# The residual's way back into SBUF in a two-layer hybrid trunk: loaded in halves by ACT's queue, partial sums added in halves by GpSimd's

**Trace summary.** The page is one execution under the profiler, slowest core; times in us unless marked ns, Lnnn a source line. Parts: engine busy times, 40 slices in busy tenths (PEclk is TensorE's granted clock), DMA queues, the critical chain, the costliest instruction groups (busy, mean ns, idle before and its releaser), DMA issues.

```text
span 1914.2 us, 37507 instructions
## 1 busy us (share of the span) xinstructions
PE 1835.3 (96%) x14824; PEld 1810.9 (95%) x14824; DVE 1510.2 (79%) x2321; ACT 1066.4 (56%) x1539; POOL 291.9 (15%) x372
## 2 busy tenths in 40 slices
PE   6999998999999999979999999979999999999896
PEld 6999998998999999979999999979999999999896
DVE  7889976768589799758689798857785897988575
ACT  6656655445456565545466565634544665656353
POOL 0011011340110110202110101113202101011022
PEclk9999999999999999989999999989999999999898
DMA  5656679522345765884355766883223656659641
GB/s 168 155 152 180 149 192 268 155 80 67 117 138 144 182 173 154 231 193 143 125 141 137 197 162 155 240 206 109 78 89 111 166 149 184 165 154 259 163 136 46
DMA packets 80545, 297.16 MB, mean 155 GB/s; under 512 B 9136, under 2 KB 11472, under 8 KB 79104
## 3 DMA queue, kind: packets, MB, share of 16 engines
q1 hardware_dynamic: 52576, 184.87, 30.5%
q0 software_dynamic: 27808, 110.03, 26.6%
HBM read 267.00 MB, written 25.74 MB: 153 GB/s over the span
## 4 chain that ended last, share of the span: by engine, by line
PE 78%; DMA 11%; DVE 7%; issue 3%; ACT 1%; POOL 0%; DVEq 0%; SPq 0%; POOLq 0%; ACTq 0%
PE main L751 19%; PE main L717 18%; PE main L756 10%; PE main L913 8%; PE aux L751 7%; DMA w_lo<-weights_dram 4%; DMA x<-d_part 4%; PE aux L913 4%; PE aux L756 4%; PE aux L1015 2%; DMA x<-x_spill 2%; PE main L806 2%; PE aux L717 1%; PE aux L963 1%; DVE w_lo L1676 1%
## 5 line engine op out<-in xcount | busy, mean ns | idle before, releaser
L751 PE MATMUL main<-part_hi,w_hi 128*128 128x260 f32 x1296 | 330.1, 285 | 10.2 <-DVE tmp L1835 6.4
L751 PE MATMUL main<-part_lo,w_hi 128*128 128x260 f32 x1296 | 327.5, 284 | 0.0
L751 PEld LDWEIGHTS main<-part_hi,w_hi 128*128 128x128 f32 x1296 | 245.9, 190 | 13.5 <-DVE tmp L1835 8.4
L756 PE MATMUL main<-part_hi,w_lo 128*128 128x260 f32 x1296 | 218.0, 286 | 39.0 <-DMA w_lo<-weights_dram 39.0
L751 PEld LDWEIGHTS main<-part_lo,w_hi 128*128 128x128 f32 x1296 | 245.7, 190 | 0.0
L1153 ACT ACTIVATE w_hi<-tau 128x1024 fp32r<-128x1024 f32 x104 | 110.3, 1060 | 217.0 <-PE main L756 192.4
L756 PEld LDWEIGHTS main<-part_hi,w_lo 128*128 128x128 f32 x1296 | 182.7, 191 | 40.9 <-DMA w_lo<-weights_dram 40.9
L621 POOL DMA_DIRECT2D w_lo<-weights_dram x104 | 92.4, 889 | 813.2 <-ACT w_lo L1141 813.2
L717 PE MATMUL main<-part_hi,w_hi 128*128 128x260 f32 x944 | 192.7, 285 | 2.0 <-DVE tmp L1719 2.0
L751 PE MATMUL main<-sig,w_hi 128*128 128x260 f32 x1280 | 187.2, 290 | 4.5 <-issue 4.5
L717 PE MATMUL main<-part_hi,w_lo 128*128 128x260 f32 x944 | 190.0, 283 | 0.0
(11 more groups left out here) (326 smaller groups left out, 4542.9 us busy)
## 6 DMA issues: line engine op xcount, KB each, us to landing
raw<-weights_dram SPq DMA_DIRECT2D x344, 512.0 KB, 3.7
w_lo<-weights_dram POOLq DMA_DIRECT2D x104, 512.0 KB, 6.4
d_part<-tmp POOLq DMA_DIRECT2D x64, 260.0 KB, 5.2
x<-d_part POOLq DMA_DIRECT2D x8, 2080.0 KB, 16.7
x_spill<-x POOLq DMA_DIRECT2D x6, 1040.0 KB, 4.7
x<-x_spill POOLq DMA_DIRECT2D x3, 2080.0 KB, 12.2
x<-x_in_dram SPq DMA_DIRECT2D x4, 520.0 KB, 6.9
x<-tmp POOLq DMA_DIRECT2D x4, 520.0 KB, 3.7
```

What stands on the lines that cost most here:

```text
L751: pe.matmul(ps, hi_w[:, w], xx(k), start=(start and k == 0 and b == 0), stop=False, skip_group_check=True)
L756: last = pe.matmul(ps, lo_w[:, k * P:(k + 1) * P], hi_x(k), start=False, stop=(stop and k == KH - 1), skip_group_check=True)
```

**Old kernel.**

| | before |
|---|---|
| time, median of 3 | 1915.42 us (1915.09 to 1916.64) |
| the profiled execution: its own time, its span | 1915.94 us, 1914.2 us |
| TensorE (PE) busy | 1835.3 us, 96% |
| VectorE (DVE) busy | 1510.2 us, 79% |
| ScalarE (ACT) busy | 1066.4 us, 56% |
| GpSimd (POOL) busy | 291.9 us, 15% |
| queue q1 (hardware), share of 16 engines | 184.87 MB, 30.5% |
| queue q0 (software, GpSimd's), share of 16 engines | 110.03 MB, 26.6% |
| chain that ended last | PE 78%, DMA 11%, DVE 7%, issue 3% |
| of the chain: DMA w_lo<-weights, x<-d_part, x<-x_spill | 4%, 4%, 2% |

**Task.**

```python
def swiglu(x, wg, wu, wd):
    return (jax.nn.silu(x @ wg) * (x @ wu)) @ wd
...
x = x + 0.5 * swiglu(rms_norm(x, n_ffn1[i]), w_ffn1_gate[i], w_ffn1_up[i], w_ffn1_down[i])
mix, v, new_buf, hT = hybrid_mix(rms_norm(x, n_mix[i]), ...)
x = x + mix
x = x + 0.5 * swiglu(rms_norm(x, n_ffn2[i]), w_ffn2_gate[i], w_ffn2_up[i], w_ffn2_down[i])
gate = jax.nn.sigmoid(rms_norm(x, n_ple[i]) @ w_ple_gate[i])
x = x + gate * (p @ w_ple_proj[i])
```

**Patch.** ACT's queue issues the plain load, in two halves of four tiles each, when it comes to tile 3 of the last chunk. GpSimd issues the first add in two halves, at tiles 6 and 7, and both halves of the second add at tile 8; a half add waits for the transfer before it on the same half alone, and VectorE waits for each half where it first needs it. Beside this, the sums of h on VectorE (sums_raw, three dependent operations) are cut in two: the first stays where it was, the other two come after c22 and lo12 of the next tile.

```diff
-        reload_s = sem("reload_s")
+        brought = [sem(f"brought{q}") for q in range(2)]
+        reload_s = [sem(f"reload_s{q}") for q in range(2)]
...
-                pool.wait_ge(reload_s, 48 * (2 * l + 1))
+                for q in range(2):
+                    pool.wait_ge(reload_s[q], 32 * (2 * l + 1))
...
+            def add(f, c, q):
+
+                h = slice(q * KH, (q + 1) * KH)
+                if c:
+                    pool.wait_ge(reload_s[q], 32 * f + 16)
+                else:
+                    pool.wait_ge(brought[q], 16 * (f + 1))
+                pool.dma_start(x[:, h, :], d_part[c, :, h, :], accum_op=ALU.add,
+                               max_dma_last_dim=8 * TOK).then_inc(reload_s[q], 16)
...
-                        if c == DOWN_CHUNKS and t == 5:
-                            pool.wait_ge(unit, n + 2 * DOWN_PAIRS)
-                            pool.dma_start(x[:, :, :], x_spill if f else x_in).then_inc(reload_s, 16)
                         if c == DOWN_CHUNKS and t == 6:
                             for b in range(4):
                                 pool.wait_ge(d_out[b], 16 * sent_by(f, b))
-                            pool.wait_ge(reload_s, 48 * f + 16)
-                            pool.dma_start(x[:, :, :], d_part[0], accum_op=ALU.add,
-                                           max_dma_last_dim=8 * TOK).then_inc(reload_s, 16)
+                            add(f, 0, 0)
                         if c == DOWN_CHUNKS and t == 7:
-                            pool.wait_ge(reload_s, 48 * f + 32)
-                            pool.dma_start(x[:, :, :], d_part[1], accum_op=ALU.add,
-                                           max_dma_last_dim=8 * TOK).then_inc(reload_s, 16)
+                            add(f, 0, 1)
+                        if c == DOWN_CHUNKS and t == 8:
+                            add(f, 1, 0)
+                            add(f, 1, 1)
...
                         act.wait_ge(unit, n + 2 * g)
+                        if last and g == DOWN_PAIRS:
+                            for q in range(2):
+                                half = slice(q * KH, (q + 1) * KH)
+                                act.dma_start(x[:, half, :], (x_spill if f else x_in)[:, half, :]).then_inc(brought[q], 16)
...
-                a, b = (0, 2) if c == 0 else (2, 0)
+                a = 0 if c == 0 else 2
                 to = sum_raw(i)
                 dve.tensor_tensor(to[:, 0:2, :], ...).then_inc(sh_raw, 1)
+
+            def sums_raw2(f, c, i):
+
+                at = 3 * sums_of(f, c, i) - 3
+                v = sum_raw(KH - 1) if c == 0 and i == 0 else four(tmp[:, 2:4, :])
+                a, b = (0, 2) if c == 0 else (2, 0)
+                to = sum_raw(i)
                 dve.wait_ge(sh_raw, at + 1)
...
                             sums_raw(f, c, k // 2)
+                            dve.wait_ge(sh_raw, 3 * sums_of(f, c, k // 2) - 2)
+
+                    def tile_sums2(t):
+                        k = whole - tiles + t
+                        if not last and t >= pairs and k % 2:
+                            sums_raw2(f, c, k // 2)
                         if first and t == 2:
                             sums_raw(f, c, 0)
+                            sums_raw2(f, c, 0)
...
                         tile_sums(g - 1)
                         c22(g)
                         lo12(n + 2 * g + 2, S + g + 1)
+                        tile_sums2(g - 1)
                         lo_b(n + 2 * g + 2, S + g + 1)
...
                         hidden(t)
                         tile_sums(t)
+                        tile_sums2(t)
                         h_lo(t)
...
-                        dve.wait_ge(reload_s, 48 * (f + 1))
                         for j in range(XT):
+                            if j % KH == 0:
+                                dve.wait_ge(reload_s[j // KH], 32 * (f + 1))
                             dve.wait_ge(unit, d + j + 1)
```

**Estimate beforehand.** TensorE's waits for w_lo behind whole adds in GpSimd's queue, in the four last chunks, were taken as the bound. 49 at stake less 4 waits less 1 sharing gives 44 us: 1915.4 - 44 = about 1871 us, range 1857 to 1892.

**After the run.** Change in run time: -2.4%.

| | before | after |
|---|---|---|
| time, median of 4 | 1915.32 us | 1869.83 us (1869.25 to 1871.13) |
| ratio to before, 95% interval | | 0.9762 [0.9745, 0.9779] |
| span of the profiled execution | 1914.2 us | 1868.2 us |
| queue q0 (GpSimd's), MB moved | 110.03 | 101.51 |
| queue q10 (ACT's), MB moved | none | 8.52 |

The account below looks back on a forecast made before the run.

Parts of the forecast that it names:

- What was at stake: Last chunks of the four FFNs: 37.3 us of TensorE idle time plus 12 us of lower clock, about 49 us.
- Half an add ahead of each of the last two w_lo, and w_lo just in time: GpSimd's queue, last chunks: half of a 15 to 19 us add ahead; w_lo lands about when wanted.
- The late second adds: Last chunks: the other whole part follows the last w_lo, needed at x's first tiles only some 20 us later.
- The load on ACT's queue: Last chunks: plain reload starts some 8 us sooner, first add skips a 2 us wait; sharing and issue cost perhaps 1 us.
- The waits left: TensorE's remaining waits for w_lo in the last chunks: 1 us in each FFN, 4 us in all.
- The sums of h on VectorE: Reordered sums of h move short VectorE work; counted as nothing.
- The strongest case against: Third-queue reload slows mid-chunk weight loads, late adds delay first x tile: 12 us per FFN back, about 1919 us; no separate chance.

**Why the time came out at 1870 us.**

**The main cause.** In the last chunk of each FFN TensorE waited for w_lo transfers (512 KB each, one for every tile, which TensorE needs for one product of that tile) that lay behind whole adds of the residual in GpSimd's queue. The change puts one half add ahead of each of the last two w_lo transfers and the whole second add behind the last one. These two transfers landed after 6.8 to 8.9 us instead of 14.9 to 17.7. The waits for w_lo in the four last chunks fell from 37.3 to 7.6 us, the granted clock around them rose from means of 0.90 to 0.95 (70 us windows) to 1.00, and these chunks took 43.5 us less. With the load on ACT's queue but whole adds in their old places the kernel took 1917.05 us, no less than before, with 38 us of those waits. With the second add behind the last w_lo, but both halves of the first issued together, it took 1891.11 us with 20 us of waits. With the load back on GpSimd's queue and the adds as changed it took 1862.34 us with 0.4 us of waits. So the new places of the adds carry the gain, all but the 1 to 2 us of the reordered sums below: about 24 us came with the second add behind the last w_lo (the sums included), and 21 us more with the first add in two places. The move of the load to ACT's queue carries none of it.

The w_lo that the kernel before issued at 831.45 us, 0.8 us behind a whole add, took 17.75 us to land, against 6.4 us in the median. On such a queue the Trainium skill, "DMA: Bandwidth & Descriptors", section "Two DMAs through the same engine are not ordered", states that within one queue of one DMA engine descriptors start in order. The traces agree, with those 17.75 us.

Point by point:

- **What was at stake: right.** The prediction took 37 us of idle time and 12 us of lower clock, 49 us in all. The kernel with hardly a wait left (load on GpSimd's queue, half adds) spent 398.6 us in the four last chunks, taken from the down products that close the middle chunk to the first of the last one. The kernel before spent 449.4 us there, 50.8 us more. The share of the clock, 12 us, was 13.8 us in the changed kernel.
- **Half an add ahead of each of the last two w_lo, and w_lo just in time: right.** Neither of the two was waited for after the change. With both halves of the first add ahead of the last w_lo but one, that one landed after 11.7 to 12.9 us and came late in every FFN.
- **The late second adds: right.** They were forecast to be wanted some 20 us later and to land in time; when VectorE took up the residual's first tile it waited 2.46 us for TensorE, as before the change, and for no add.
- **The load on ACT's queue: the step that failed.** It was counted as a help: the load to start some 8 us sooner, and the first add 2 us sooner in each FFN, for 1 us in all of shared engines and issue time. In the second FFN the load started only 2.8 us sooner (47.5 us after the down products that close the middle chunk, instead of 50.3). There the first add followed the w_lo before it by 2.3 us instead of 3.5; what it waited for last was now the last send of a partial sum to DRAM (d_part), which took 11.3 us to land beside the load, against 5.3 us in the median. The cost was 7.5 us: beside the load one w_lo in each FFN took 10.4 to 10.7 us to land, and TensorE waited 1.8 to 2.0 us for it. With the load given back to GpSimd's queue that w_lo was issued 0.6 us sooner, since ACT did not issue the load ahead of it, and landed after 6.0 to 6.7 us. The w_lo behind the load was issued some 9 us later and was not waited for either.
- **The waits left: the right kind, in the wrong place.** The 4 us that the prediction left were put at the last two w_lo, where there were none; the 7.6 us that were measured lay under ACT's load. So costs that were put at 5 us (4 of waits, 1 of sharing) came to 7.4 us, the time that the last chunks gave back with the load on GpSimd's queue.
- **The sums of h on VectorE, counted as nothing: a small gain.** With these sums put back in one piece, the kernel took 1872.75 us, 2.9 us more by the medians, with overlapping intervals. Outside the last chunks the span fell by 2.5 us. The three stretches between the last chunks, in which TensorE waited at most 0.2 us for w_lo, took 1118.0 and 1118.5 us in the two kernels with the sums in one piece, and 1116.4 to 1117.2 us in the four with the sums cut. So 1 to 2 us of the 2.5 us go with that cut, by one trace of each kernel; the rest stays open.

The sum of 44 us met the measured 45.5 us because errors nearly cancelled: 50.8 us at stake, less 7.4 us given back under ACT's load, plus about 2 us elsewhere, against the forecast of 49 less 4 less 1. That it came so close is partly luck.

The strongest case against, that the load on a third queue slows transfers in mid-chunk and the late adds hold up the first x tile, by 12 us in each FFN, had its first half: the slowing was there, at 1.9 us in each FFN. The second half did not come.

**What to carry to other kernels.**

When a small transfer that an engine waits for shares a queue with large ones that nobody waits for, read from the timeline what is issued ahead of it, cut the large ones so that one piece fits between two small ones, and put the rest behind the last. A separate queue for a large transfer can cost time, as it did here: look whether it would have fitted into a gap of the old queue, and what lands later beside it. Try the parts of such a change one at a time, since a gain of 53 us and a loss of 7.5 us can stand in the same diff.

**What the runs showed of the hardware.**

A plain load of 2.1 MB on ACT's queue did not only take its own time. Beside it, with the DMA engines' share at 1.02 and 336 GB/s moved (790 to 800 us of the changed kernel), a w_lo of 512 KB on GpSimd's queue landed after 10.4 us, where 6.5 us is the median. With the same load on GpSimd's queue, the w_lo ahead of it landed after 6.0 to 6.7 us and the one behind it after 8.5 to 8.9 us, and TensorE waited for neither. The Trainium skill, "DMA: Bandwidth & Descriptors", section "Issuing engines are not separate DMA queues", states that transfers from ACT, SP and GpSimd run on the same 16 DMA engines and interleave, so that several issuers save only issue time. The traces agree that they share, with those 10.4 us beside the load.

The waits cost more than their length here: in the changed kernel the last chunks fell by 43.5 us for 29.7 us of waits, since the work between and after the waits had run in part at the lower clock level: the same 3320 or so matmuls kept TensorE busy for 412.1 us before and 398.3 us after.
